# Layer 0's output projection, its second norm and the first feed-forward units without a meeting between them

**Trace summary.** The page is one execution under the profiler, slowest core; times in us unless marked ns, Lnnn a source line. Parts: engine busy times, 40 slices in busy tenths (PEclk is TensorE's granted clock), DMA queues, the critical chain, the costliest instruction groups (busy, mean ns, idle before and its releaser), DMA issues.

```text
span 2850.7 us, 39807 instructions
## 1 busy us (share of the span) xinstructions
PE 2468.7 (87%) x15802; PEld 2095.7 (74%) x15802; DVE 1668.5 (59%) x1990; ACT 1125.7 (39%) x1370; POOL 360.3 (13%) x160
## 2 busy tenths in 40 slices
PE   5996798698779999969977886979599999999993
PEld 5995686334779999969965863349488888888883
DVE  6853765524423122158627655243689898989895
ACT  4441000453222112134420004532577777777773
POOL 2330000000133333313310000002100000000001
PEclk9997888696889999989978986969799999999997
DMA  4220311300022343122203113001799999999993
GB/s 150 78 61 16 127 53 51 121 23 30 31 96 87 106 149 110 61 94 78 69 16 127 53 51 123 22 30 38 309 420 401 380 381 383 381 387 379 384 376 113
DMA packets 115995, 452.28 MB, mean 159 GB/s; under 512 B 12834, under 2 KB 47522, under 8 KB 86370
## 3 DMA queue, kind: packets, MB, share of 16 engines
q1 hardware_dynamic: 110882, 431.92, 41.3%
q0 software_dynamic: 2624, 9.44, 1.0%
q10 hardware_dynamic: 2304, 8.39, 0.7%
HBM read 415.00 MB, written 42.95 MB: 161 GB/s over the span
## 4 chain that ended last, share of the span: by engine, by line
PE 78%; DVE 12%; ACT 4%; issue 2%; DMA 2%; POOL 1%; another core or an unknown queue 1%; DVEq 0%; SPq 0%; ACTq 0%; POOLq 0%; PEldq 0%
PE ps_buf L508 31%; PE ps_buf L2334 12%; PE ps_buf L2338 6%; PE ps_buf L2365 6%; PE ps_buf L1161 3%; PE ps_buf L2371 3%; PE ps_buf L1196 2%; ACT arena L1735 2%; PE ps_buf L1651 2%; PE ps_buf L1685 1%; PE ps_buf L1149 1%; PE ps_buf L1838 1%; DVE h_buf L572 1%; PE ps_buf L2349 1%; DVE xl_buf L576 1%
## 5 line engine op out<-in xcount | busy, mean ns | idle before, releaser
L508 PE MATMUL ps_buf<-xh_buf,whl_buf 128*128 128x288 f32 x3648 | 663.2, 302 | 76.6 <-POOLq L165 40.5
L2456 DVE TENSOR_TENSOR ring_lo<-ring,high_buf 128x2048 fp32r<-128x2048 f32 (+2 forms) x288 | 594.4, 2108 | 51.7 <-ACT high_buf L2412 49.5
L508 PEld LDWEIGHTS ps_buf<-xh_buf,whl_buf 128*128 128x128 f32 x3648 | 549.6, 192 | 89.5 <-issue 65.0
L2412 ACT CAST high_buf<-ring 128x2048 fp32r<-128x2048 f32 (+2 forms) x288 | 503.0, 1764 | 127.2 <-PE ps_buf L2338 69.0
L508 PE MATMUL ps_buf<-xl_buf,whl_buf 128*128 128x288 f32 x1824 | 398.4, 300 | 0.0
L496 POOL TENSOR_TENSOR whl_buf<-arena,whl_buf 128x1024 fp32r<-128x1024 f32 (+1 forms) x114 | 294.1, 2579 | 602.1 <-ACTq L165 601.5
L493 ACT CAST whl_buf<-arena 128x1024 fp32r<-128x1024 f32 (+1 forms) x114 | 124.7, 1094 | 495.5 <-PE ps_buf L508 476.2
L508 PEld LDWEIGHTS ps_buf<-xl_buf,whl_buf 128*128 128x128 f32 x1824 | 299.0, 193 | 0.0
L2334 PE MATMUL ps_buf<-high_buf,xbh_buf 128*128 128x512 f32 (+1 forms) x768 | 289.8, 377 | 5.3 <-ACT high_buf L2412 5.3
L2334 PE MATMUL ps_buf<-high_buf,xbl_buf 128*128 128x512 f32 (+1 forms) x768 | 288.3, 375 | 0.0
L2338 PE MATMUL ps_buf<-ring_lo,xbh_buf 128*128 128x512 f32 (+1 forms) x768 | 196.1, 377 | 0.0
(11 more groups left out here) (519 smaller groups left out, 3395.8 us busy)
## 6 DMA issues: line engine op xcount, KB each, us to landing
ring<-d_moe_up SPq DMA_DIRECT2D x128, 1024.0 KB, 7.5
ring<-d_moe_dn SPq DMA_DIRECT2D x80, 1024.0 KB, 7.4
ring<-d_moe_up SPq DMA_DIRECT2D x64, 768.0 KB, 6.6
arena<-d_w_in SPq DMA_DIRECT2D x54, 512.0 KB, 3.6
arena<-d_w SPq DMA_DIRECT2D x44, 512.0 KB, 3.6
arena<-d_w SPq DMA_DIRECT2D x16, 704.0 KB, 4.0
arena<-d_pages_c SPq DMA_DIRECT2D x64, 128.0 KB, 2.1
cols_buf<-d_w_out SPq DMA_DIRECT2D x16, 512.0 KB, 3.6
```

The costliest lines, as they stand in the source:

```text
L508: last = nc.tensor.matmul(ps_buf[0:rows, b + a_, 0:HALF], w, m[:, a_ * HALF:(a_ + 1) * HALF], start=start, stop=stop)
L2412: ac.copy(high_part(n), ring[:, 2048 * slot:2048 * slot + unit_cols(n % BLOCK_UNITS)])\
L2456: ve.tensor_tensor(low_part(n), ring[:, at:at + unit_cols(n % BLOCK_UNITS)], high_part(n).bitcast(F32), ALU.subtract).then_inc(S("moe_lo"), 1)
```

**Timings so far.**

| what | before |
|---|---|
| time, median of three | 2845.48 us |
| span of the profiled execution | 2850.7 us |
| TensorE matmul busy | 2468.7 us (87%) |
| VectorE busy | 1668.5 us (59%) |
| ScalarE busy | 1125.7 us (39%) |
| GpSimd busy | 360.3 us (13%) |
| all products of `unit_products` and the ones (L508), share of the chain that ended last | 31% |

**Task.**

```python
def rmsnorm(x, w):
    xf = x.astype(jnp.float32)
    y = xf * lax.rsqrt(jnp.mean(xf * xf, axis=-1, keepdims=True) + RMS_EPS)
    return (y * w.astype(jnp.float32)).astype(x.dtype)

def swiglu(x, w1, w3, w2):
    return (jax.nn.silu(x @ w1) * (x @ w3)) @ w2
...
        x = x + jnp.concatenate([h_ml, h_rw, h_ns], -1).astype(dt) @ w_out[l]
        xn2 = rmsnorm(x, norm_ffn_w[l])
        if l % 2 == 0:
            ff = swiglu(xn2, ffn_w1[l // 2], ffn_w3[l // 2], ffn_w2[l // 2])
```

**Modification.** In layer 0 the high and low parts of the mixed heads get buffers of their own (`XHW`, `XLW`), written directly. While the output projection runs, each finished tile of `x` is multiplied by the norm's weights, split into `XH` and `XL`, squared and added to the sum. The row factor (one over the root of the mean square) is no longer applied to the tiles; VectorE multiplies it onto the gate and up products when it takes them out of PSUM (`ffn_rs`), before Silu, which now reads SBUF. The product with ones stands behind the first up unit. The up products use four pairs of PSUM banks in place of two. The first feed-forward weights are loaded and split behind the last units of the output projection; the meeting is gone, and the zeroed buffer is written behind the second pair of up units. Layer 1 does the same work as before.

```diff
--- before.py
+++ after.py
+        xhw_buf = put_at("xhw_buf", KD * T, place["cols"] + 2 * KD * P, F32R)
+        xlw_buf = put_at("xlw_buf", KD * T, place["cols"] + 2 * KD * P + KD * T, F32R)
...
+        fsp = Space(h_buf, 0, 2560)
+        sq_sum = fsp.take(T)
+        sq_one = fsp.take(2, T)
+        ffn_rs = fsp.take(T)
...
+        def ffn_square(k):
+            return sq_sum if k == 0 else sq_one[:, k % 2, :]
+
+        def ffn_x_act(a, k):
+            ac = nc.scalar
+            ac.wait_ge(S("wo_out"), k + 1)
+            a(ac.mul(XH[:, k, :], x[:, k, :], V("nffn", k)), S("ffn_norm_hi"))
+            if k >= 3:
+                ac.wait_ge(S("ffn_norm_added"), k - 2)
+            a(ac.activation(ffn_square(k), x[:, k, :], ACT.Square), S("ffn_norm_squares"))
+
+        def ffn_x_dve(v, k):
+            ve = nc.vector
+            ve.wait_ge(S("ffn_norm_hi"), k + 1)
+            v(ve.scalar_tensor_tensor(XL[:, k, :], x[:, k, :], V("nffn", k), XH[:, k, :].bitcast(F32), ALU.mult,
+                                      ALU.subtract), S("ffn_norm_done"))
+            ve.wait_ge(S("ffn_norm_squares"), k + 1)
+            if k:
+                v(ve.tensor_tensor(sq_sum, sq_sum, ffn_square(k), ALU.add), S("ffn_norm_added"))
+
+        def wo_first_act(a):
+            for k in range(KD):
+                a(nc.scalar.copy(XHW[:, k, :], hmix[:, k, :]), S("wo_x_hi"))
+                if k < 3:
+                    wo_hi(a, k)
+            for c in range(3, KD):
+                wo_hi(a, c)
+                ffn_x_act(a, c - 3)
+            for u in range(2):
+                ex_hi(a, 0, u)
+                ffn_x_act(a, KD - 3 + u)
+            ffn_x_act(a, KD - 1)
+            ex_hi(a, 0, 2)
+
+        def wo_first_pe():
+            for c in range(KD):
+                nc.tensor.wait_ge(S("wo_split"), c + 1)
+                if c >= 3:
+                    nc.tensor.wait_ge(S("wo_out"), c - 2)
+                unit_products(c % 3, KD, UNIT, XHW, XLW, 2 * (c % 3),
+                              (lambda k: nc.tensor.wait_ge(S("wo_x"), k + 1)) if c == 0 else None)\
+                    .then_inc(S("wo_done"), 1)
+
+        def wo_first_dve(v):
+            ve = nc.vector
+            for k in range(KD):
+                ve.wait_ge(S("wo_x_hi"), k + 1)
+                v(ve.tensor_tensor(XLW[:, k, :], hmix[:, k, :], XHW[:, k, :].bitcast(F32), ALU.subtract), S("wo_x"))
+            ve.wait_ge(S("wo_residual"), 32)
+            for c in range(KD):
+                ve.wait_ge(S("wo_done"), c + 1)
+                v(ve.tensor_tensor(halves(x[:, c, :]), halves(x[:, c, :]), two(2 * (c % 3)), ALU.add), S("wo_out"))
+                if c:
+                    ffn_x_dve(v, c - 1)
+            ffn_x_dve(v, KD - 1)
...
+        def ex_slot(u):
+            return (u + 2) % 3
+
         def ex_sp(e):
             for u in range(NUN):
                 sync.wait_ge(S("ex_raw_free"), e * NUN + (u + 1))
                 src = A["w13"][e * 2 * FC + u] if u < 2 * FC else A["w2"][e * KD + (u - 2 * FC)]
-                sync.dma_start(raw(u % 3, nk_of(u)), src).then_inc(S(f"ex_raw_in_{u % 3}"), 16)
+                sync.dma_start(raw(ex_slot(u), nk_of(u)), src).then_inc(S(f"ex_raw_in_{u % 3}"), 16)
                 if e == 1 and u < NBK:
                     sync.dma_start(A["xs"][P * u:P * u + P], zero_buf).then_inc(S("g_zero"), 16)
+
+        def ex_hi(a, e, u):
+            ac = nc.scalar
+            ac.wait_ge(S(f"ex_raw_in_{u % 3}"), e * (16 * NUN // 3) + 16 * (u // 3 + 1))
+            if e == 0 and u < 3:
+                ac.wait_ge(S("wo_done"), KD - 2 + u)
+            else:
+                ac.wait_ge(S("ex_unit_done"), e * NUN + (u + 1))
+            split_hi(a, ex_slot(u), raw(ex_slot(u), nk_of(u)), nk_of(u), UNIT, S("ex_w_hi"))
 
         def ex_act(a, e):
             ac = nc.scalar
             for u in range(NUN):
-                ac.wait_ge(S(f"ex_raw_in_{u % 3}"), e * (16 * NUN // 3) + 16 * (u // 3 + 1))
-                ac.wait_ge(S("ex_unit_done"), e * NUN + (u + 1))
-                split_hi(a, u % 3, raw(u % 3, nk_of(u)), nk_of(u), UNIT, S("ex_w_hi"))
+                if e or u >= 3:
+                    ex_hi(a, e, u)
+                if e == 0 and u == 3:
+                    ac.wait_ge(S("ffn_norm_mean"), 1)
+                    a(ac.activation(ffn_rs, ffn_rs, ACT.Sqrt), S("ffn_norm_root"))
                 if u >= 3 and u % 2 == 1 and (u - 3) // 2 < FC:
                     f = (u - 3) // 2
-                    ac.wait_ge(S("ex_unit_done"), e * NUN + (2 * f + 1 + FREE_PARTS))
-                    ac.wait_ge(S("ex_h"), e * FC + (f + 1))
-                    a(ac.activation(halves(sg[:, f % 2, :]), two(0), ACT.Silu), S("ex_silu"))
+                    ac.wait_ge(S("ex_scaled"), e * FC + (f + 1))
+                    a(ac.activation(sg[:, f % 2, :], sg[:, f % 2, :], ACT.Silu), S("ex_silu"))
 
         def ex_pool(g, e):
             for u in range(NUN):
                 nc.gpsimd.wait_ge(S("ex_w_hi"), e * NUN + (u + 1))
-                split_lo(g, u % 3, raw(u % 3, nk_of(u)), nk_of(u), UNIT, S("ex_w_ready"), S("ex_raw_free"))
+                split_lo(g, ex_slot(u), raw(ex_slot(u), nk_of(u)), nk_of(u), UNIT, S("ex_w_ready"), S("ex_raw_free"))
 
         def ex_pe(e):
             pe = nc.tensor
@@ -2558,12 +2618,22 @@
                 pe.wait_ge(S("ex_w_ready"), e * NUN + (u + 1))
                 if u < 2 * FC:
                     f, w = u // 2, u % 2
-                    if f and w == 0:
-                        pe.wait_ge(S("ex_silu"), e * FC + f)
-                    if f and w == 1:
-                        pe.wait_ge(S("ex_h"), e * FC + (f + 2))
-                    unit_products(u % 3, KD, UNIT, XH, XL, 2 * w)\
+                    if f >= 2 and w == 0:
+                        pe.wait_ge(S("ex_h"), e * FC + f + 1)
+                    if e == 0 and u < 2:
+                        pe.wait_ge(S("wo_out"), KD - 1 + u)
+                    if e == 0 and u == 2:
+                        pe.wait_ge(S("ffn_norm_mean"), 1)
+                    if e == 1 and u == 2:
+                        pe.wait_ge(S("ex_out_free"), KD + FREE_OUT)
+                    before = None
+                    if e == 0 and u == 0:
+                        before = lambda k: pe.wait_ge(S("ffn_norm_done"), k + 1)
+                    unit_products(ex_slot(u), KD, UNIT, XH, XL, 4 * (f % 2) + 2 * w, before)\
                         .then_inc(S("ex_unit_done"), 1)
+                    if e == 0 and u == 0:
+                        pe.wait_ge(S("ffn_norm_added"), KD - 1)
+                        wide(6, tb("ones"), sq_sum).then_inc(S("ffn_norm_sum"), 1)
                 else:
                     c = u - 2 * FC
                     pe.wait_ge(S("ex_out_free"), e * KD + (c + 1))
@@ -2572,18 +2642,31 @@
                         def before(k):
                             if k in (0, FC - 1):
                                 pe.wait_ge(S("ex_h"), e * FC + ((FC - 1 if k == 0 else FC) + 2))
-                    unit_products(u % 3, FC, UNIT, HH, HL, 4 + 2 * (c % 2),
+                    unit_products(ex_slot(u), FC, UNIT, HH, HL, 4 + 2 * (c % 2),
                                   before).then_inc(S("ex_unit_done"), 1)
 
         def ex_dve(v, e):
             ve = nc.vector
+            rs = halves(ffn_rs)
+            if e == 0:
+                ve.wait_ge(S("ffn_norm_sum"), 1)
+                v(ve.tensor_scalar(rs, two(6), 1.0 / D, 1e-6, ALU.mult, ALU.add), S("ffn_norm_mean"))
+                ve.wait_ge(S("ffn_norm_root"), 1)
+                v(ve.reciprocal(ffn_rs, ffn_rs))
+                ve.wait_ge(S("kv_outs"), 32)
             for f in range(FC):
-                ve.wait_ge(S("ex_silu"), e * FC + (f + 1))
+                b = 4 * (f % 2)
+                ve.wait_ge(S("ex_unit_done"), e * NUN + (2 * f + 1 + FREE_PARTS))
+                v(ve.tensor_tensor(halves(sg[:, f % 2, :]), two(b), rs, ALU.mult), S("ex_scaled"))
                 ve.wait_ge(S("ex_unit_done"), e * NUN + (2 * f + 2 + FREE_PARTS))
                 h = htmp[:, f % 2, :]
-                v(ve.tensor_tensor(halves(h), halves(sg[:, f % 2, :]), two(2), ALU.mult))
+                v(ve.tensor_tensor(halves(h), two(b + 2), rs, ALU.mult))
+                ve.wait_ge(S("ex_silu"), e * FC + (f + 1))
+                v(ve.tensor_tensor(h, h, sg[:, f % 2, :], ALU.mult))
                 v(ve.tensor_copy(HH[:, f, :], h))
                 v(ve.tensor_tensor(HL[:, f, :], h, HH[:, f, :].bitcast(F32), ALU.subtract), S("ex_h"))
+                if e == 0 and f == 1:
+                    v(ve.memset(zero_buf, 0.0), S("ex_zeros"))
             for c in range(KD):
                 ve.wait_ge(S("ex_unit_done"), e * NUN + (2 * FC + c + 1 + FREE_PARTS))
                 v(ve.tensor_tensor(halves(x[:, c, :]), halves(x[:, c, :]), two(4 + 2 * (c % 2)), ALU.add),
...
                     if l == 0:
-                        wo_dve(v)
```

(42 more changed lines are left out.)

**Outcome.** The kernel now needs 1.3% less time.

| kernel | median us (lowest to highest, runs) | ratio to before, 95% interval |
|---|---|---|
| before | 2848.26 (2843.48 to 2851.81, 4) | |
| after | 2808.57 (2802.02 to 2817.97, 4) | 0.9865 [0.9844, 0.9885] |

The change makes the kernel 1.35% faster, 33 to 44 us by the interval. The profiled execution after has a span of 2816.1 us, against 2850.7 us.

What follows compares the result with a forecast made beforehand. TensorE was taken to set the time whenever it has work, so only its waiting could be won: -32, -2 and -2.5 us, sum -36.5 us, giving 2809 us, 8 times in 10 between 2802 and 2818.

Steps and rivals of the forecast that it cites:

- The gap between the projection and the up products: Between the output projection's last product and first up unit: of 33.35 us about 1 us stays, for the ones; -32 us.
- The slow start behind the gap: First 431 matmuls after the gap: 0.139 us each against 0.134 in the projection; without idling this costs nothing, -2 us.
- the start of the projection: At the output projection's start VectorE no longer copies the high part for each tile TensorE waits for: -2.5 us.
- The way to the other side: Up units: longer VectorE and ScalarE chain makes TensorE wait 2 us in each of 22 pairs, 44 us, 2853 us; slower: 0.015.

**Why the prediction was right.**

**The gap between the projection and the up products was the gain, as predicted.** The prediction had 33.35 us of norm, meeting, load and splits go from the path, with about 1 us left for the product with ones. In the changed kernel the chain holds one unbroken piece of TensorE work of 474.37 us across that place. The product with ones delays the second up unit by about 1 us: two products that stand 0.80 us apart elsewhere stand 1.77 us apart around it, at 768.62 and 770.39 (the timeline of the kernel after, 768 to 771 us, TensorE).

```profile
767.82 0.43 PE L516 MATMUL ps_buf<-xl_buf,whl_buf 128*128 128x288 f32 x2
...
768.62 0.43 PE L516 MATMUL ps_buf<-xl_buf,whl_buf 128*128 128x288 f32 x2
...
770.39 0.43 PE L516 MATMUL ps_buf<-xl_buf,whl_buf 128*128 128x288 f32 x2
```

So 32.4 us of the 35.0 us by which the stage became shorter come from here; the prediction had 32.

**Both halves of the gap were needed, and they add.** With norm and projection overlapped but the first weights loaded only after the last residual add, the stage took 24.9 us less than before; with the weights early but the norm left in place, it took 9.6 us less; their sum is 34.5 us, the whole change 35.0 us. The gap was a sum in series, about 24.4 us of norm and 9 us of zeroed buffer, load and splits, not two waits side by side of which one hid the other. Its end in the chain of the kernel before, 690 to 860 us (start us, us, what; the first row is the norm's last step, the second the zeroed buffer):

```profile
790.13 0.77 DVE xl_buf L576
...
791.38 0.92 DVE cols_buf L2685
...
792.50 3.83 DMA arena<-d_w
796.36 1.05 ACT whl_buf L493
...
797.52 2.36 POOL whl_buf L496
```

The greater part is the norm: the row factor moved behind the products, so TensorE no longer waits for sum, root, reciprocal and eight scaled tiles.

**The slow start behind the gap was worth the predicted 2 us.** In the kernel before, the granted clock was 0.57 in the gap, 0.81 in the first 13.93 us behind it, and 1.00 later; the changed kernel stayed at 1.00 from 764 to 1160 us. In those 13.93 us TensorE got through 87 matmuls, and through 103 in as long a stretch from the same place after the change: 16 of 0.134 us, about 2.1 us. What the gap alone does not explain, 35.0 - 32.4 = 2.6 us, is of this size. With the weights late, an idle time of 8.0 us cost 10.1 us in all, so 2.1 us came on top there as well, with the clock at 0.86 behind it. The Trainium skill ("TensorE: Matmul & The Clock Gate", Part 1: The HAM clock gate) names two levels for this clock, 1.2 GHz when TensorE is idle and 2.4 GHz when it is busy. The trace agrees: taken by single microseconds the granted clock is 0.50 from 772 to 805 us, through the idle time and the first 5 us of work behind it, and 1.00 from 806 us on, so 0.57 and 0.81 are means of the two levels.

**The term that failed was the start of the projection.** The prediction gave 2.5 us to the split that VectorE no longer copies. From ScalarE's first split to the first residual add, the three traced kernels with the new split took 19.4, 18.1 and 18.8 us, and the three with the old one 19.4, 19.5 and 19.3 us: a mean of 0.6 us. Part of the scatter is the load of the third weight, which no edit set: 4.45, 3.57 and 3.38 us with the new split, about 3.5 us with the old. Counted from the end of that load it is 10.5, 10.1 and 11.0 us against 11.5 us in each of the three others, so the new split was worth 0.5 to 1.4 us. The copies were the last wait before the change, as the prediction had it (the copy at 720.26 and TensorE's unbroken work from 720.84 on). The step that failed is to take all of this wait as saved: TensorE's own work in the first unit was put at nothing. With the copies it did most of that unit between its waits, and had 9 matmuls left behind the last one (1.2 us at a clock of 1.00). Without them its unbroken work starts 5 us nearer to the first split, but with some 33 matmuls left, and these took 5.9 to 6.8 us at a mean clock of 0.60 to 0.71 (711.94 to 715.95 in the kernel after: pairs of products 0.48 us apart, later 0.27). At full clock they would take about 4.4 us, an estimate from 0.134 us each, so the low clock alone cost 1.5 to 2.3 us, most of the 2.5.

**The way to the other side did not open.** The prediction's strongest case against was a longer VectorE and ScalarE chain for each pair of up units, at 2 us a pair. VectorE works half as much again there, and TensorE was busy for 376.00 of 376.00 us. By the code the doubled PSUM pairs let that chain end a whole pair of units later; the doubling was not tried by itself. The timeline of the kernel after, 855 to 885 us, hints that two pairs of banks would have held once the stage runs evenly:

```profile
866.33 0.76 DVE L2663 TENSOR_TENSOR cols_buf<-ps_buf,h_buf 128x576 f32<-128x576 f32 x1 [5.64 <-PE ps_buf L516]
...
870.49 0.76 DVE L2667 TENSOR_TENSOR hl_buf<-cols_buf,hh_buf 128x576 fp32r<-128x576 f32 x1
872.73 0.76 DVE L2660 TENSOR_TENSOR arena<-ps_buf,h_buf 128x576 f32<-128x576 f32 x1 [1.48 <-PE ps_buf L516]
```

The chain of the pair whose up product is read at 866.33 ends at 871.25, and the next up unit, the first that would need those banks, starts when the gate unit before it ends, at 872.7. This is a reading of the rows; no run shows it.

**The size of the timed difference.** Two comparisons gave ratios of 0.9865 [0.9844, 0.9885] and 0.9875 [0.9829, 0.9921], 39.7 and 36.1 us between medians; the traces place 35 us, all of it behind the projection's last add. The remainder is scatter: ScalarE's first split, ahead of which none of the six kernels traced differs, starts anywhere from 693.85 to 702.65 us, and what follows the stage takes 1624.9 to 1631.5 us. The forecast was 36.5 us, with the projection's start 1 to 2 us too high. That its 2809 us lies 0.4 us from the first measured median is luck: the second median of the same kernel is 2812.75 us.

**What to carry to other kernels.**

A row factor of a norm commutes with the product behind it: apply it to the product's output, and only the weights of the norm and the splits have to precede the product, tile by tile, under the product before. When a gap in the chain is a series of steps of different kinds, hiding one kind gives only its own share (here 9.6 or 24.9 of 35 us), so read from the chain which steps are in series and move all of them. Add to an idle gap the slow clock behind it, here about 2 us, and price a saved copy on a helper engine by what is left behind it: here the copies were the last wait, and yet 0.5 to 1.4 us came of the 2.5 forecast, because TensorE's own work, part of it at low clock, stood next.

**What the runs showed of the hardware that was not expected.**

An addition of two tiles in SBUF on VectorE (128x576) took 0.76 us alone and 2.73 to 2.75 us when it began while a GpSimd split was under way. The timeline of the kernel after, 730 to 737 us, VectorE and then GpSimd:

```profile
731.93 0.82 DVE L2035 SCALAR_TENSOR_TENSOR xl_buf<-x_buf,small,xh_buf 128x576 fp32r<-128x576 f32 x1
732.90 2.74 DVE L2039 TENSOR_TENSOR h_buf<-h_buf 128x576 f32<-128x576 f32 x1
...
732.19 2.83 POOL L504 TENSOR_TENSOR whl_buf<-cols_buf,whl_buf 128x1024 fp32r<-128x1024 f32 x1 [3.63 <-ACTq L165]
```

The addition ends 0.6 us after the split does, as if it had waited for it. The Trainium skill ("GPSIMD Engine Reference", 1. Specifications) says that GpSimd shares its SBUF interfaces with VectorE and contends with instructions of two SBUF inputs; the trace agrees for this addition, 2.74 us against 0.76 us. A rounding copy of one tile grew as well, to 2.54 us (at 791.12) from 0.46 us (at 778.90).

Which of the two grows goes by which began first. A GpSimd split takes 2.40 us in most rows of the kernel before; one that began 0.56 us before the end of a VectorE operation of two tiles took 2.83 us (the rows above), one that began 0.21 us before such an end took 2.49 us (at 745.27), and one that began 0.05 us into an addition took 2.96 us (at 766.74), while that addition kept its 0.76 us.

The grown additions cost no time, since TensorE was the bound while they ran. At the projection's start the same thing does stand on the path: there a subtraction of two tiles took 2.23 us (at 709.61) beside a split, and TensorE waits for it. Against 0.76 us that is about 1.5 us, an estimate from these rows, and the kernel before has it too (2.25 us, at 712.39). No run took it away.

A stage that no edit touched moves from run to run by up to 8.8 us (the start of ScalarE's first split, above), a quarter of what the whole change gives. Marks within one stage repeat far better: from the projection's last add to the last add of the feed-forward, three kernels whose work there is the same took 423.37 us each.
